# Head pairs, freed slots, spread norm weights and unread matmuls in a hybrid decoder layer on eight cores

## The chip, the cores and the metric

The kernel runs on all 8 cores of one Trainium2 chip, one program on different data, without exchange between the cores. The time is that of the slowest core, in device microseconds (us).

## What is computed

One layer of a hybrid decoder over 1024 tokens of width 1024, batch 1. Everything is float32.

```python
h = rms_norm(x, norm_in);  proj = h @ w_in            # split into the parts below
oa = dsa_attention(rms_norm(qa), rms_norm(ka), va, qi, ki, wi) * silu(za)   # 8 heads of 64
ob = rms_norm(hgrn2_recurrence(silu(qb), fb, ib, lb)) * silu(gb)            # 4 heads of 128
kc, vc = split(rms_norm(mem, norm_mem) @ w_mem_kv)                          # 256 memory tokens
oc = memory_attention(rms_norm(qc), rms_norm(kc), vc) * silu(zc)            # 4 heads of 128
merged = sum over n of sigmoid(gates[n]) * (branch[n] @ w_branch[n])        # branches oa, ob, oc
out = x + merged @ w_out
```

Branch A's indexer scores every earlier key, `score[t, s] = sum over heads of relu(qi . ki) * wi`, and keeps the 256 largest for each query; the attention runs over those with ALiBi slopes. Branch B is a gated recurrence, f = lb + (1 - lb) sigmoid(fb), S_t = diag(f_t) S_(t-1) + (1 - f_t) outer i_t.

## The kernel before

**Split of the work.** Core c owns the 128 queries of block c. Its x is shifted so that these are always the last of eight row tiles; earlier tiles that don't exist are zero and masked. Each core computes the keys and values of all 1024 rows (jobs `ki`, `fb`, `ka`, `va`, `ib`) and everything else for its own rows alone. So all cores run the same instructions.

**Products in three matmuls.** Each operand of a projection is split into a high part in a faster float format (fp32r) and a low part, the rest; `three` (L1151) issues hi*hi, hi*lo and lo*hi into the same PSUM tile. Below, a unit is one such triple.

**Weights.** `plan` cuts all weights into 97 chunks of 128x1024 (512 KB) in the order of use. A chunk is loaded by SP into a slot of `raw` (`load`, L448), its high part is copied to a slot of `w_hi` (`hi`, by ScalarE at L615 or VectorE at L854) and its low part, raw minus high, is written over raw (`lo`, by VectorE at L860 or POOL at L506). The sets `HI_DVE` and `LO_DVE` list VectorE's chunks: 47 of the high parts and 56 of the low ones. There are 7 slots of each kind. `places` gives each chunk the slot that is free earliest. A slot is free when the job that last uses it is done: SP's load and the `hi` wait on `proj_done`, which counts whole jobs. `SPLIT_AT` says at which step of the order ScalarE, VectorE and POOL place a chunk's split: the step of the job that frees its slot plus `LAG` (default 1), at least one before its first use. Every engine takes its instructions strictly in the written order, and at its step a split waits in the engine's queue with all behind it. On POOL the splits of a step stand ahead of that step's own work.

**Order.** `timeline` is a hand-written list of steps for all engines: `rows` a (normalize, transpose and split one of ten row tiles: the own, two of the memory, seven earlier ones), `job` (a projection: PE's product, and its reading by ScalarE or VectorE), and the steps of the branches. In `rows` a, ScalarE makes the sum of squares and the factor (`rms`, L624), VectorE scales by factor and norm weights (L835), PE transposes eight 128x128 tiles (`turn`, L1276), ScalarE writes the high part (L643) and VectorE the low part (L843). Projections over all rows wait for the last tile. PE doesn't only take jobs at their step: before each of its other steps `fill` (L1266) issues up to `FILL` units (half units for `va` and `ib`) of jobs ahead, if `may_start` and `is_split` allow. Four PSUM banks (`pj`) go around among the jobs; `BEFORE` lists the jobs whose readings a job must wait for. The two PSUM tiles `px` belong to the steps. `TOPK_AT` spreads the 32 rounds of top-k (max and match_replace, L901 and L902) over VectorE's steps.

**The start.** SP loads x tile 0, then the two norm weight rows, each broadcast from memory to 128 partitions (`load_gain`, L462), chunks and further tiles. In the list, later x tiles wait until a tile's buffer has been transposed (L458); all loads share SP's one queue.

**Branch A.** `ka` j projects the keys of heads 2j and 2j+1 for all rows; `kmean` and `kother` normalize them. `attend` h has PE transpose the probabilities of head h, issue the logits of head h+1 and the product with the values (L1462); VectorE masks the logits and takes the row minimum (L1017), ScalarE the exponential (L721); VectorE divides and gates into `oa` (L1133 to L1135).

**The tail.** After head 7, `bturn` 0 transposes all of `oa`, ScalarE and VectorE split it (L756, L1078), jobs `br` (0,0) and (0,1) project the two halves (12 matmuls each), VectorE multiplies with the gate and adds to `merged` (L960, L961). `mturn` transposes and splits half of `merged` (L813, L1140), jobs `wo` 0 and 1 take four k tiles each for both halves of the output, VectorE adds the residual (L967), SP stores (L486). Where the splits of the last chunks stand (chunk: step): 81 to 83 at job `ka` 3, 84 to 87 at `kmean` 3, 88 to 91 at `bturn` 0, 92 and 93 at `mturn` 0, 94 and 95 at job `wo` 0, 96 at `mturn` 1.

Row tiles and early jobs as PE's fills come out of the lists, in units:

```
step      before                    after
rows 0    qc 2                      qc 4
rows 1    qc 2                      qc 4
rows 2    qc 4                      -
rows 3    kc0 6                     kc0 6
rows 4    kc0 2, kc1 4              kc0 2, kc1 8, vc0 6
rows 5    kc1 4                     vc0 2, vc1 8, qi 1
rows 6    vc0 6                     qi 5
rows 7    vc0 2, vc1 8              -
rows 9    qi 5                      qi 2
```

## Time and profile before

| | us |
|---|---|
| median of 3 runs | 498.68 |
| the runs | 495.74, 498.68, 507.9 |
| profiled execution, span of the slowest core (7) | 498.0 |
| spans of the eight cores | 486.9 to 498.0 |
| PE busy, of that span | 432.7 |
| VectorE (DVE) busy | 376.1 |
| ScalarE (ACT) busy | 215.8 |
| POOL busy | 159.0 |

The span runs from the first to the last instruction of one profiled execution on that core; the runs are timed by themselves. For the profiled execution only the span is recorded, and what lies around it is not: the runs' median is 0.7 us above it. Busy times of PE are modelled at their ends, so a busy PE isn't PE at its best; the granted clock is 1.00 at 2.4 GHz and 0.50 at 1.2 GHz. All rows below are of core 7.

### The profile page before, as it was taken

The numbers are of one execution on the slowest core, as the hardware profiler recorded it, in microseconds if no ns is written. First come the engines' busy times: TensorE is split into PE (matmuls) and PEld (weight loads), VectorE is DVE, ScalarE is ACT, GpSimd is POOL, SyncE is SP. The second block draws the span as 40 slices with busy tenths as digits, with TensorE's granted clock in tenths as the row PEclk, the third lists the DMA queues.
The fourth block names the chain that finished last, engine by engine and source line by source line (L and its number), as shares of the span: only waits on it lengthen the run. The fifth ranks groups of instructions, "written<-read, shape, count | busy, mean of one in ns | idle before, by whom it ended". The sixth has DMA issues, their size and how long they took to land.

```text
span 498.0 us, 6021 instructions; the slowest of 8 cores (486.9 to 498.0 us)
## 1 busy us (share of the span) xinstructions
PE 432.7 (87%) x2348; PEld 371.2 (75%) x2348; DVE 376.1 (76%) x429; ACT 215.8 (43%) x281; POOL 159.0 (32%) x115
## 2 busy tenths in 40 slices
PE   0657986999899969999899999997999799968876
PEld 0445764887688859999788899985777678757654
DVE  1787888627588879999997979979536769493594
ACT  2364634332575856223125323343367266744310
POOL 1341604106110765523126463710111202052460
PEclk9987989989899998999999999999899999985579
DMA  8957427141114141020244054451061142360043
GB/s 173 336 168 255 139 81 281 49 162 50 43 42 168 44 170 42 1 86 0 86 170 168 5 191 145 170 170 42 1 221 74 43 157 97 118 241 21 5 165 126
DMA packets 16300, 58.63 MB, mean 118 GB/s; under 512 B 1936, under 2 KB 1936, under 8 KB 16272
## 3 DMA queue, kind: packets, MB, share of 16 engines
q1 hardware_dynamic: 16272, 58.25, 33.8%
q8 instruction: 19, 0.31, 0.3%
q14 instruction: 9, 0.07, 0.1%
...
## 4 chain that ended last, share of the span: by engine, by line
PE 43%; DVE 30%; DMA 11%; ACT 7%; issue 6%; SPq 1%; POOL 1%; ACTq 0%; DVEq 0%
PE pj L1152 11%; PE pj L1154 11%; PE pj L1153 11%; DMA raw<-in_w 9%; DVE w_hi L854 5%; DVE w_lo L860 4%; DVE score L902 4%; DVE m L901 4%; PE px L1462 3%; PE px L1276 3%; DMA gain_rows<-in_gains 2%; DVE bb L976 1%; ACT w_hi L615 1%; DVE bf L996 1%; PE px L1444 1%
## 5 line engine op out<-in xcount | busy, mean ns | idle before, releaser
L506 POOL TENSOR_TENSOR w_lo<-raw,w_hi 128x1024 fp32r<-128x1024 f32 x41 | 109.4, 2677 | 267.7 <-ACT w_hi L615 157.1
L1152 PE MATMUL pj<-w_hi,h_hi 128*128 128x256 f32 (+1 forms) x360 | 118.1, 328 | 9.0 <-DVE h_lo L843 4.9
L1153 PE MATMUL pj<-w_lo,h_hi 128*128 128x256 f32 (+1 forms) x360 | 115.1, 320 | 0.0
L1154 PE MATMUL pj<-w_hi,h_lo 128*128 128x256 f32 (+1 forms) x360 | 115.0, 320 | 0.0
L860 DVE TENSOR_TENSOR w_lo<-raw,w_hi 128x1024 fp32r<-128x1024 f32 x56 | 94.8, 1703 | 18.4 <-ACT w_hi L615 17.2
L1152 PEld LDWEIGHTS pj<-w_hi,h_hi 128*128 128x128 f32 x360 | 70.1, 195 | 15.5 <-DVE h_lo L843 5.3
L1154 PEld LDWEIGHTS pj<-w_hi,h_lo 128*128 128x128 f32 x360 | 70.1, 195 | 4.5
L1153 PEld LDWEIGHTS pj<-w_lo,h_hi 128*128 128x128 f32 x360 | 70.2, 195 | 4.0 <-issue 0.2
L615 ACT ACTIVATE w_hi<-raw 128x1024 fp32r<-128x1024 f32 x50 | 51.2, 1053 | 29.6 <-DMA raw<-in_w 29.5
L1152 PE MATMUL pj<-h_hi,w_hi 128*128 128x512 f32 x144 | 59.4, 413 | 1.6 <-POOL w_lo L506 1.6
L854 DVE CAST w_hi<-raw 128x1024 fp32r<-128x1024 f32 x47 | 50.1, 1072 | 10.1 <-DMA raw<-in_w 8.3
L1154 PE MATMUL pj<-h_hi,w_lo 128*128 128x512 f32 x144 | 57.3, 398 | 0.0
L1153 PE MATMUL pj<-h_lo,w_hi 128*128 128x512 f32 x144 | 57.3, 398 | 0.0
L901 DVE MAX8 m<-score 128x8 f32<-128x1024 f32 x32 | 39.1, 1221 | 0.5
L902 DVE MATCH_REPLACE8 score<-m,score 128x1024 f32<-128x1024 f32 x32 | 38.7, 1209 | 0.0
L1152 PEld LDWEIGHTS pj<-h_hi,w_hi 128*128 128x128 f32 x144 | 27.8, 193 | 8.4 <-issue 2.8
L1153 PEld LDWEIGHTS pj<-h_lo,w_hi 128*128 128x128 f32 x144 | 27.7, 193 | 6.4 <-issue 0.8
L1154 PEld LDWEIGHTS pj<-h_hi,w_lo 128*128 128x128 f32 x144 | 27.7, 193 | 6.1
L1276 PE MATMUL px<-ident,xt 128*128 128x128 f32 x80 | 13.0, 319 | 17.1 <-DVE xt L835 17.1
L1276 PEld LDWEIGHTS px<-ident,xt 128*128 128x128 f32 x80 | 11.2, 165 | 19.2 <-issue 11.6
L1462 PEld LDWEIGHTS px<-va,pr 128*128 128x128 f32 x128 | 20.3, 243 | 2.3 <-ACT pr L807 1.5
L1462 PE MATMUL px<-va,pr 128*128 128x65 f32 x128 | 20.0, 323 | 1.1 <-ACT pr L807 1.1
...
## 6 DMA issues: line engine op xcount, KB each, us to landing
raw<-in_w SPq DMA_DIRECT2D x97, 512.0 KB, 5.6
xt<-in_x SPq DMA_DIRECT2D x8, 512.0 KB, 6.9
gain_rows<-in_gains SPq DMA_DIRECT2D x2, 512.0 KB, 10.5
xt<-in_mem SPq DMA_DIRECT2D x2, 512.0 KB, 13.1
xo<-in_x SPq DMA_DIRECT2D x1, 512.0 KB, 4.3
...
```

Of the source, the lines that this page charges most:

```text
L506: pool.tensor_tensor(w_lo[:, RAW_AT[c], :], raw[:, RAW_AT[c], :], w_hi[:, HI_AT[c], :].bitcast(F32), ALU.subtract).then_inc(sem("w_lo_pool ...
L615: act.activation(w_hi[:, HI_AT[c], :], raw[:, RAW_AT[c], :], ACT.Copy).then_inc(sem("w_hi_act"), 1)
L854: dve.tensor_copy(w_hi[:, HI_AT[c], :], raw[:, RAW_AT[c], :]).then_inc(sem("w_hi_dve"), 1)
L860: dve.tensor_tensor(w_lo[:, RAW_AT[c], :], raw[:, RAW_AT[c], :], w_hi[:, HI_AT[c], :].bitcast(F32), ALU.subtract).then_inc(sem("w_lo_dve"), 1)
L901: link(dve.max(m8[:], score[:]))
L902: link(dve.match_replace(score[:], m8[:], score[:], TAKEN))
L976: link(dve.tensor_tensor_scan(b[:], reset[:], b[:], 0.0, ALU.mult, ALU.add))
L1152: pe.matmul(o, a_hi, b_hi, start=first, stop=False)
L1153: pe.matmul(o, a_hi, b_lo, start=False, stop=False)
L1154: return pe.matmul(o, a_lo, b_hi, start=False, stop=last)
L1276: last = pe.transpose(dst[:, i * P:(i + 1) * P], src[:, i * P:(i + 1) * P], ident[:])
L1462: last = pe.matmul(px[h % 2][:, 0:A_DIM + 1], pt[h % 2][:, i * P:(i + 1) * P], va[:, i, h, :], start=i == 0, stop=i == NT - 1)
```

## The change

1. **Norm weights.** One DMA brings both rows (8 KB) to one partition. PE multiplies a row of ones with them, four matmuls of 128x512 into `pj`, VectorE copies the two tiles to `gain_rows`. PE waits for both copies before its first projection.
2. **Slots freed by parts.** A chunk's slot is free when the matmuls that use the chunk are done (`parts_done`, `bra_half`, `y_half`), not the whole job.
3. **More slots.** Once the last projection over all rows (`ka` 3) is done, columns 0 to 511 of `h_hi` and `h_lo` serve as four more slots (chunks 84 to 87 and 95, 96).
4. **Head pairs.** `aturn` i transposes and splits heads 2i and 2i+1 as soon as they are done; job `bra` projects both halves of the output pair by pair, in two banks. In `fill` its units lie: four in front of head 5's transposition, two in front of head 7's, two behind `aturn` 3. Gate and merge go by halves, and `mturn` 0 waits for the first.
5. **Unread matmuls.** `warm` issues bfloat16 matmuls of 512 columns that nobody reads, 22 in all, at seven places from head 7 on.
6. **Orders.** `HI_DVE` has 42 chunks, `LO_DVE` 53; `LAG`, `FILL`, `TOPK_AT` and `timeline` are written anew, with values for nearly every step; `ib` and `va` come in other orders; POOL's splits of a step stand behind its own work. The last splits (chunk: step) now: 81 to 87 at `aturn` 1, 88 to 91 at `kmean` 3, 92 to 95 at `aturn` 2, 96 at job `wo` 0. High parts of chunks 0 to 10 by VectorE: all before; 0, 1, 4, 8, 10 after.

```diff
--- before.py
+++ after.py
...
+WARM = {("exp", 7): 3, ("pt", 7): 3, ("aturn", 3): 4, ("bra", 3): 3, ("mturn", 0): 3, ("wo", 0): 4, ("wo", 1): 2}
...
+        ("job", "br", (2, 1)), ("qaturn",), ("job", "ka", 0), ("kmean", 0), ("kother", 0), ("attend", -1),
+        ("job", "ka", 1), ("attend", 0), ("job", "gate", (1, 0)), ("kmean", 1), ("kother", 1), ("attend", 1),
+        ("job", "br", (1, 0)), ("attend", 2), ("job", "ka", 2), ("aturn", 0), ("kmean", 2), ("kother", 2),
+        ("job", "gate", (1, 1)), ("attend", 3), ("job", "br", (1, 1)), ("attend", 4), ("aturn", 1), ("job", "ka", 3),
+        ("kmean", 3), ("job", "gate", (0, 0)), ("kother", 3), ("attend", 5), ("attend", 6), ("job", "gate", (0, 1)),
+        ("aturn", 2), ("attend", 7), ("aturn", 3), ("job", "bra", 0), ("mturn", 0), ("job", "wo", 0), ("mturn", 1),
...
+        elif kind == "bra":
+            return [((kind, hf, k), ("w_branch", 0, BR_A), range(k, k + 2), [(hf * HALF, hf * HALF + HALF)])
+                    for k in range(0, NH, 2) for hf in range(2)]
...
+    freed, FREED_BY, parts = [], {}, 0
+    for j, (kind, n) in enumerate(JOBS):
+        for i, c in enumerate(USES[j]):
+            if LAST_USER[c] != j:
+                continue
+            freed.append(c)
+            if i == len(USES[j]) - 1:
+                FREED_BY[c] = ("proj_done", j + 1)
+            elif kind == "bra" and i == len(USES[j]) - 2:
+                FREED_BY[c] = ("bra_half", 1)
+            elif (kind, n, i) == ("wo", 1, 1):
+                FREED_BY[c] = ("y_half", 1)
+            else:
+                parts += 1
+                FREED_BY[c] = ("parts_done", parts)
+    FREED_NO = {c: n for n, c in enumerate(freed)}
+
+    last_of_h = max(j for j, (kind, _) in enumerate(JOBS) if kind in TWO_BANKS or kind in ("va", "ib"))
+
     def places(n):
 
 
         free, place, after = [(-1, i) for i in range(n)], [], []
+        free += [(FREED_NO[USES[last_of_h][-1]], n + i) for i in range(KT // 2)]
         for c in range(NCH):
             at, i = min(free)
-            free[free.index((at, i))] = (LAST_USER[c], i)
+            assert i < n or len(CHUNKS[c][2]) == 2
+            free[free.index((at, i))] = (FREED_NO[c], i)
             place.append(i)
-            after.append(max([at] + after[-1:]))
+            after.append(freed[at] if at >= 0 else -1)
...
+        h_lo_at = (cur[0] + 31) // 32 * 32
         h_lo = sb("h_lo", [P, KT, S], F32R)
+        cur[0] = h_lo_at
+        h_raw = sb("h_raw", [P, KT, S])
...
+        def part_of(ring, rest, slot, cols):
+            if slot < RING:
+                return ring[:, slot, cols]
+            k, c0 = divmod(cols.start, HALF)
+            assert cols.stop <= k * HALF + HALF
...
             def load(c):
                 if RAW_AFTER[c] >= 0:
-
-                    sp.wait_ge(sem("proj_done"), RAW_AFTER[c] + 1)
-                sp.dma_start(raw[:, RAW_AT[c], :], w[c]).then_inc(sem(f"raw_in{RAW_AT[c]}"), 16)
+                    sp.wait_ge(*freed_by(RAW_AFTER[c]))
+                src = w[c] if RAW_AT[c] < RAW else w[c].rearrange("p (i n) -> p i n", i=2)
...
-            def load_gain(i):
-
-                sp.dma_start(gain_rows[i][:], gains_in[i:i + 1, :].broadcast_to([P, D])).then_inc(sem(f"gain_in{i}"), 16)
-
+            sp.dma_start(gains[:], gains_in).then_inc(sem("gains_in"), 16)
             load_rows(0)
-            load_gain(0)
             load(0)
             load(1)
-            load_gain(1)
...
-                        if RAW_AFTER[c] == JOB[step[1:]]:
+                        if LAST_USER[RAW_AFTER[c]] == JOB[step[1:]]:
...
             for at, step in enumerate(TL):
-                for c in chunks_at(at):
-                    lo(c)
...
+                for c in chunks_at(at):
+                    lo(c)
...
+                elif step[0] == "aturn":
+                    i = step[1]
+                    act.wait_ge(sem("a_turned"), i + 1)
+                    if i == 0:
+                        act.wait_ge(*read("br", (BR_C, 1)))
+                    act.activation(br_hi[0][:, i, :], px[0][:, HALF:HALF + P], ACT.Copy).then_inc(sem("a_high"), 1)
...
+            def spread_gain(i):
+                dve.wait_ge(sem("gain_spread"), i + 1)
+                dve.tensor_copy(gain_rows[i][:], pj[:, i * D:(i + 1) * D]).then_inc(sem("gain_rows"), 1)
+
+            spread_gain(0)
+            dve.wait_ge(sem("gain_rows"), 1)
             scale(0)
+            spread_gain(1)
+            dve.wait_ge(sem("gain_rows"), 2)
...
+                elif kind == "bra":
+                    for hf in range(2):
+                        m, p = merged[:, HALVES[hf]], ps[:, HALVES[hf]]
+                        dve.wait_ge(*((sem("proj_done"), j + 1) if hf else (sem("bra_half"), 1)))
+                        dve.wait_ge(*read("gate", (BR_A, hf)))
+                        g = gt[GATE_NO[(BR_A, hf)] % 2]
+                        link(dve.scalar_tensor_tensor(out=g[:], in0=g[:], scalar=1.0, in1=p, op0=ALU.add, op1=ALU.mult))
+                        last = dve.tensor_tensor(m, m, g[:], ALU.add)
+                        last.then_inc(done if hf else sem("merged_half"), 1)
...
+                if kind == "bra":
+                    for k in range(NH):
+                        warm(("bra", k))
+                        pe.wait_ge(sem("a_low"), k + 1)
+                        for hf in range(2):
+                            c = USES[j][k // 2 * 2 + hf]
+                            pe.wait_ge(*low_part(c))
+                            w = slice(k % 2 * HALF, (k % 2 + 1) * HALF)
+                            last = three(ps[:, HALVES[hf]], br_hi[0][:, k, :], br_lo[0][:, k, :], hi_part(c, w),
+                                         lo_part(c, w), k == 0, k == NH - 1)
+                            if k % 2:
+                                last.then_inc(freed_by(c)[0], 1)
+                            yield
+                    return
...
+                        elif i == kt - 1 and LAST_USER[c] == j:
+                            last.then_inc(sem("parts_done"), 1)
...
+            pe.wait_ge(sem("ones_row"), 1)
+            pe.wait_ge(sem("gains_in"), 16)
+            for i in range(2):
+                for b in range(2):
+                    at = i * D + b * HALF
+                    last = pe.matmul(pj[:, at:at + HALF], ones_row[:], gains[:, at:at + HALF], start=True, stop=True)
+                last.then_inc(sem("gain_spread"), 1)
...
+            def warm(at):
+
+                n = WARM.get(at, 0)
+                if n:
+                    pe.wait_ge(sem("a_out"), A_HEADS - 1)
+                for _ in range(n):
+                    pe.matmul(px[0][:, 0:HALF], reset[:, 0:P], reset[:, 0:HALF], start=True, stop=True)
+
...
+                elif kind == "aturn":
+                    fill(filling("aturn", step))
+                    i = step[1]
+                    warm(step)
+                    pe.wait_ge(sem("a_out"), 2 * i + 2)
+                    after_aturns()
+                    pe.wait_ge(sem("a_krms"), sum(s[0] == "kmean" for s in TL[:at]))
+                    turn(px[0][:, HALF:HALF + P], oa[:, i * P:(i + 1) * P], 1).then_inc(sem("a_turned"), 1)
```

## Rows read from the trace of the kernel before

**Rows 1.** The page: busy us by engine; shares of the chain by engine.

```profile
PE 432.7 (87%) x2348; PEld 371.2 (75%) x2348; DVE 376.1 (76%) x429; ACT 215.8 (43%) x281; POOL 159.0 (32%) x115
...
PE 43%; DVE 30%; DMA 11%; ACT 7%; issue 6%; SPq 1%; POOL 1%; ACTq 0%; DVEq 0%
```

**Rows 2.** By stage: window, length, busy us (instructions) per engine, clock, DMA share, GB/s.

```profile
0.00:87.50 87.50, 55.43 (x234) 44.06 (x234) 62.40 (x68) 39.69 (x72) 28.31 (x42) 0.92 0.65 206
87.50:200.00 112.50, 105.70 (x530) 90.31 (x531) 82.86 (x93) 59.33 (x65) 37.82 (x17) 0.94 0.24 84
200.00:336.00 136.00, 132.49 (x976) 125.18 (x976) 124.65 (x144) 46.23 (x75) 55.83 (x42) 1.00 0.30 109
336.00:440.00 104.00, 94.69 (x445) 75.60 (x444) 70.68 (x90) 57.51 (x56) 16.30 (x8) 0.97 0.29 102
440.00:463.30 23.30, 19.98 (x86) 17.58 (x84) 11.59 (x16) 7.45 (x8) 7.37 (x3) 0.58 0.23 91
463.30:498.00 34.70, 24.36 (x84) 18.51 (x84) 23.93 (x21) 5.57 (x7) 13.36 (x5) 0.79 0.30 106
```

**Rows 3.** Timeline, 0 to 20 us: start, length, instruction, [idle before, releaser].

```profile
6.59 0.20 ACT L619 ACTIVATE ssq<-ssq 128x1 f32<-128x1 f32 x1
...
9.98 1.28 DVE L835 SCALAR_TENSOR_TENSOR xt<-xt,ssq,gain_rows 128x1024 f32<-128x1024 f32 x1 [9.98 <-DMA gain_rows<-in_gains]
...
18.24 0.80 PE L1152 MATMUL pj<-w_hi,h_hi 128*128 128x512 f32 x1 [4.89 <-DVE h_lo L843]
```

**Rows 4.** The chain that ended last, to 90 us: start, length, what.

```profile
39.02 9.44 DMA raw<-in_w
48.48 2.41 DVE w_hi L854
...
74.07 6.20 DMA raw<-in_w
...
86.20 1.15 DVE h_lo L843
```

**Rows 5.** Groups: busy us, mean ns | idle before; last, DMA issues with us to landing.

```profile
L506 POOL TENSOR_TENSOR w_lo<-raw,w_hi 128x1024 fp32r<-128x1024 f32 x41 | 109.4, 2677 | 267.7 <-ACT w_hi L615 157.1 <-DVE w_hi L854 110.5
L860 DVE TENSOR_TENSOR w_lo<-raw,w_hi 128x1024 fp32r<-128x1024 f32 x56 | 94.8, 1703 | 18.4 <-ACT w_hi L615 17.2
L615 ACT ACTIVATE w_hi<-raw 128x1024 fp32r<-128x1024 f32 x50 | 51.2, 1053 | 29.6 <-DMA raw<-in_w 29.5
L1444 PE MATMUL px<-ta,ones_mean_a 128*128 128x512 f32 x16 | 8.7, 670 | 4.2 <-DVE q_high L1108 3.3 <-DVE oa L1135 0.9
...
raw<-in_w SPq DMA_DIRECT2D x97, 512.0 KB, 5.6
```

**Rows 6.** Timeline of DVE, 437 to 446 us.

```profile
437.38 2.73 DVE L1121 CAST k_twice<-ta 64x1024 fp32r<-64x1024 f32 x1
440.14 3.27 DVE L1122 TENSOR_TENSOR k_low<-ta,k_twice 64x1024 fp32r<-64x1024 f32 x1
443.42 0.69 DVE L1121 CAST k_twice<-ta 64x1024 fp32r<-64x1024 f32 x1
444.15 1.22 DVE L1122 TENSOR_TENSOR k_low<-ta,k_twice 64x1024 fp32r<-64x1024 f32 x1
```

**Rows 7.** Timeline of the tail, PE and DVE, 463 to 498 us.

```profile
464.13 1.11 PE L1276 MATMUL px<-ident,oa 128*128 128x128 f32 x4 [0.84 <-DVE oa L1135]
...
476.21 0.66 PE L1276 MATMUL px<-ident,merged 128*128 128x128 f32 x4 [1.71 <-DVE merged L961]
478.57 0.76 PE L1152 MATMUL pj<-w_hi,m_hi 128*128 128x512 f32 x1 [1.70 <-DVE m_lo L1140]
...
487.03 0.60 PE L1276 MATMUL px<-ident,merged 128*128 128x128 f32 x4
489.10 0.50 PE L1152 MATMUL pj<-w_hi,m_hi 128*128 128x512 f32 x1 [1.47 <-DVE m_lo L1140]
...
494.87 0.69 DVE L967 SCALAR_TENSOR_TENSOR xo<-pj,xo 128x512 f32<-128x512 f32 x1 [1.65 <-PE pj L1154]
```

More of the change, by code:

```diff
@@ L134, in timeline @@
[L134 to L139 removed]
+        ("rows", 0), ("mask", 0), ("rows", 1), ("rows", 2), ("rows", 3), ("job", "qc", 0), ("mask", 1), ("rows", 4),
@@ L322, in hybrid_layer @@
         vcn = sb("vcn", [P, NTM, WID])
+        cur[0] = relu_at
+        gains = sb("gains", [1, 2 * D])
+        ones_row = sb("ones_row", [1, P])
         cur[0] = c_at
@@ L392, in read, with read_all @@
             return (sem("read_act" if a else "read_dve"), sum((k in READ_BY_ACT) == a for k, _ in JOBS[:j + 1]))
+        def read_all(kind, half=None):
+            return max(read(k, n) for k, n in JOBS if k == kind and half in (None, n[0]))
         def tanh_done(kind, n):
@@ L423, in lo_by_dve, with hi_part, lo_part, all_of @@
             return c in LO_DVE
+        def part_of(ring, rest, slot, cols):
[3 more added lines that the diff above has]
+            assert cols.stop <= k * HALF + HALF
+            return rest[:, 2 * (slot - RING) + k, c0:c0 + cols.stop - cols.start]
+        def hi_part(c, cols):
+            return part_of(w_hi, h_hi, HI_AT[c], cols)
+        def lo_part(c, cols):
+            return part_of(w_lo, h_lo, RAW_AT[c], cols)
+        def all_of(ring, rest, slot):
+            if slot < RING:
+                return ring[:, slot, :]
+            return rest[:, 2 * (slot - RING):2 * (slot - RING) + 2, 0:HALF]
+        def hi_of(c):
+            return all_of(w_hi, h_hi, HI_AT[c])
+        def lo_of(c):
+            return all_of(w_lo, h_lo, RAW_AT[c])
+        def raw_of(c):
+            return all_of(raw, h_raw, RAW_AT[c])
+        def freed_by(c):
+            name, count = FREED_BY[c]
+            return (sem(name), count)
         def loaded(c):
@@ L1169, in project @@
                             w = slice(k * P, (k + 1) * P)
-                            last = three(ps[:, HALVES[hf]], w_hi[:, HI_AT[c], w], w_lo[:, RAW_AT[c], w],
+                            last = three(ps[:, HALVES[hf]], hi_part(c, w), lo_part(c, w),
                                          h_hi[:, k, HALVES[hf]], h_lo[:, k, HALVES[hf]], k == 0, k == KT - 1)
@@ L1236, in may_start @@
                     return ("bturn", n[0]) in seen
+                if kind == "bra":
+                    return ("aturn", 0) in seen
                 if kind == "wo":
@@ L1249, in is_split @@
                     return True
+                if kind == "bra":
+                    return ("aturn", i // 2) in seen and SPLIT_AT[USES[j][i // 4 * 2 + i % 2]] < now[0]
                 steps = NH if kind == "br" else KT * (2 if kind in TWO_BANKS else 1)
@@ L1467, in _ @@
                     fill(filling("mturn", step))
-                    pe.wait_ge(*read("br", (BR_A, hf)))
+                    warm(step)
+                    pe.wait_ge(*(read("bra", 0) if hf else (sem("merged_half"), 1)))
                     turn(px[1][:, HALVES[hf]], merged[:, HALVES[hf]], 4).then_inc(sem("m_turned"), 1)
```

167 lines of the change are left out of this document (95 added, 72 removed), and 19 rows, old and new, of tables (LAG, TOPK_AT).

## The prediction

> **What bounds the kernel now.** I read the page first: its busy shares, and the shares of the chain. TensorE is busy 432.7 of 498.0 us and holds 43% of the chain that ended last, VectorE 30%, DMA 11% [rows 1]. Then one table by stage [rows 2]; its six windows add up to the span:
>
> - 0 to 87.5 us, the norm and transposition of the ten row tiles. PE is busy 55.4 of 87.5 us: 32 us idle. VectorE 62.4.
> - 87.5 to 200, memory attention, indexer, decays: PE idle 6.8, clock 0.94.
> - 200 to 336, branch B's levels and the value projections: PE idle 3.5 of 136, clock 1.00, VectorE 124.7. This stage is full on both engines.
> - 336 to 440, the first five heads of branch A: PE idle 9.3, clock 0.97.
> - 440 to 463.3, the last three heads: PE idle 3.3, but the clock is 0.58.
> - 463.3 to 498, branch A's projection, merge and output: PE idle 10.3, clock 0.79.
>
> So the recoverable time is at the two ends: 32 us idle in front; behind 440 us, 13.6 us idle and (1-0.58)x23.3 + (1-0.79)x34.7 = 17 us of slow clock. In the middle there is nearly none. Next the timeline of the first 20 us [rows 3] and the chain to 90 us [rows 4], to see what each early wait ends on; the groups for the prices of a split [rows 5]; and the timeline of the tail [rows 6, 7].
>
> **The change, part by part.**
>
> *Norm weights.* Now two broadcast DMAs of 512 KB bring them. The scale factor of row tile 0 is ready at 6.8 us, but the scaling starts at 9.98, on the gain DMA [rows 3]. After: one 8 KB DMA, four fp32 matmuls 128x512 and two VectorE copies. An fp32 matmul of that size is two records of 0.67 us mean [rows 5]; four cost 8x0.67 = 5.4 us, and the first two 2.7. With the DMA landed by about 4 us (an estimate: it stands ahead of the x tile, whose factor is ready at 6.8 us after a landing and three ScalarE steps) the first half is spread by 6.7, copied by 8.0 (a copy of 1024 columns taken as the scaling itself, 1.28), so tile 0 is scaled 2 us earlier; the second spread holds PE until 9.5, before it is needed. Two broadcasts less also leave the first weight chunks 1 MB of queue, at 206 GB/s [rows 2] up to 5 us. The second copy and two more VectorE splits in front of h_lo take 1.3 back. The first projection, now at 18.24 [rows 3], comes 0 to 5 us earlier; I take 3.
>
> *Slots freed by parts, and the new order of the rows.* Two chunk waits lie on the chain. At 39.02 VectorE's splits of chunks 7 to 10 wait 9.44 us for their DMA; it then does four of them, and the next scaling starts at 50.9, behind w_hi. At 74.07 chunks 15 to 18, which need vc's slots, land after 6.20 us, and the last h_lo, which frees every projection over all rows, waits behind their splits in VectorE's queue until 86.20 [rows 4]. After, qc is projected wholly in row steps 0 and 1 (three steps before), each of its chunks frees its slot alone, ScalarE instead of VectorE makes the high parts 2, 3, 5, 6, 7 and 9, and vc 1 ends in row step 5 instead of 7, so that chunks 15 to 18 can be on their way during three row tiles. SP's queue limits it: the loads of 7 to 10 still stand behind the x tile that waits for the fourth transposition, and those of 11 to 14 are now ahead of x tile 9. Bounds: nothing, or the two waits whole and the start, 9.4+6.2+3 = 18.6 us; a loss if the larger fills (16 units of three matmuls in row step 4, where 6 stood) keep transpositions back, 10 units more x 3 x 0.24 = 7 us. I take 7 beside the 3 of the start.
>
> *87.5 to 336 us.* VectorE makes 42 high parts instead of 47 and 53 low parts instead of 56; POOL 44 low parts instead of 41. At 1.70 us mean for a low part on VectorE [rows 5] and less for a high part, that is some 10 us off VectorE over the kernel. PE has 10.3 us idle here in all; matmuls are as many. POOL's splits now stand behind a step's own POOL work, which takes up to one split, 2.7 us, out of each decay or level that had one ahead. I take 3 (from +10 of gain to 8 of loss).
> Why the mean is 1.70: in rows 6 the same cast takes 2.73 us at 437.38 and 0.69 at 443.42, the same low part 3.27 at 440.14 and 1.22 at 444.15; the long ones lie beside a POOL split, which takes 2.68 us [rows 5]. The Trainium skill, "SBUF — State Buffer", Who interferes with whom, has VectorE instructions with two SBUF inputs, and copies in a two-port mode, locked out for the whole of a GpSimd instruction; the trace agrees, and by that rule each low part moved to POOL can stretch one on VectorE by up to 2.7 us, 3 of them by 8 us, which speaks against this part of the change.
>
> *Branch A by head pairs.* Each pair is transposed (1 of 4 transposes), split and projected as soon as its heads are done; br(0,0) and br(0,1), 24 matmuls behind the last head, become `bra`, of which six remain there. Six of its eight units lie in the gaps of heads 5 and 7. Added: three more small ScalarE and VectorE steps, which lie beside the heads.
>
> *Four more slots, from h_hi and h_lo once ka 3 is projected.* 20 chunks are used after ka 3. Before, 9 of them are split in the steps behind the last head; after, one (chunk 96). The low parts no longer lie between the merge and the output. New price: chunks 92 to 95 are split at `aturn` 2, ahead of the last head's output on VectorE: 3 high and 4 low parts, at most 4x1.70+3x1.1 = 10 us, beside the last head's chain, 8 us at its half clock (23.3 us for three heads [rows 2]). I charge 1.
>
> *Unread matmuls.* 22, of 512 columns; at 0.24 us (24 in 5.8 from 489.10 to 494.87 [rows 7]) 5.3 us, at half clock 10.6. They stand in waits: the one for the last head's output is 0.84 us (before 464.13 [rows 7]) against four of them, so up to 0.9 sticks out; I take 0.5.
>
> *The tail, term by term,* from 463.3: output 0.8, warm 0.5, transposition 0.3, high and low part with hand-offs 0.8, three matmuls of the first half 1.3 to 1.65, gate and merge 1.4, transposition to m_lo 2.4 (476.21 to 478.57), wo 0 5.8 at full clock (8.5 measured, 478.57 to 487.03; I take 7), the gap before wo 1 2.1, wo 1 5.8, from there 3.1 (494.87 to 498.0) [rows 7]: 25.7 against 34.7. Less 1 for the splits: 8 saved. Bounds: 10.5 with full clock, 1 with half clock to the end.
> The clock is 0.58 in 440 to 463.3 though PE is busy 20.0 of 23.3 us [rows 2]; there are only narrow matmuls there. The Trainium skill, "TensorE: Matmul & The Clock Gate", Part 1, says the gate follows recent activity of PE; by that rule the unread matmuls hold full clock and the tail is 24.2, while the row shows that a busy record alone doesn't, which would leave 33.
>
> *336 to 463.3.* 12.6 us idle and (1-0.58)x23.3+0.03x104 = 13 us of slow clock could go. The k chain before head 6 was stretched by POOL's splits by 2.73+3.27-0.69-1.22 = 4.1 us [rows 6]; after, only one POOL split stands before it. Against it: bra's 18 matmuls (4 us) move in here, and five chunks of the new slots are split at `aturn` 1, ahead of ScalarE's squares of ka 3; their DMA, 5.6 us median [rows 5], starts when ka 3 ends, which comes one head earlier. I take 7 (16 of gain to 6 of loss).
>
> Sum: 3+7+3+7+8 = 28. 498.0-28 = 470.0 of span. The three times shown are 498.68 (median), 495.74 and 507.9; the span is 0.7 below the median, so the forecast is **470.7 us**.
>
> **Rivals.**
>
> *Only the tail gains.* For it: the front waits on DMA and on SP's queue, which keeps its order; 16 units in one row step hold the transpositions back. Against: two waits of 15.6 us end on what is now freed earlier. Start 3, tail 8, heads 2: 498.7-13 = 486 us.
>
> *PE only trades waits.* PE is 87% busy [rows 1], the middle is full, and small losses in each stage use up the tail's 8: 495 us, within 2%.
>
> *Splits parked ahead of the work that frees them: slower.* ScalarE and VectorE take orders strictly in turn. From the lists: before, 10 chunks stand at a step ahead of the job that frees their slot (at `bounds`, `state`, `attend` -1 and 2); after, 21 (at `level` 6, va (0,4), `kmean` 2, `aturn` 1, `kmean` 3). Where PE has not run ahead, ScalarE waits a landing and does up to four splits before it reads the bank or squares that PE needs: 5.6+4x1.05+2.7 = 12.5 us [rows 5] (1.05 is ScalarE's high part), less some 6 of cover. Five places x 6.5 = 32 us against 28: about 503 us. It decides from four and a half uncovered places on. Against it: by the fills, gate (1,1), ka 3 and most of gate (0,0) are projected one step or more ahead of those places.
>
> *Both ends come out full.* All of the start and its two waits, full clock behind 440 us: 18.6+3+14+10.5 = 46: 452.6 us. For it: the idle is really there. Against: VectorE has 62 of 87.5 us of work in front.
>
> **How the numbers follow.** Forecast 0.58, only the tail 0.15, trade 0.10, slower rival 0.05, both ends 0.12. Its terms' bounds lie 27 us below the sum and 48 above; as they won't all be met together, I take half and a quarter of that as its own range: 457 to 483. The range is 453 to 490 us: with the low rival near its edge, it leaves out half of the low rival (0.06), the slower one and most of the trade (0.12). Two per cent is about what a measurement of this kernel can tell from no change; faster than 488.7 us: 0.58+0.12+ most of "only the tail" = 0.82; within 2%: 0.13; slower by more: 0.05.
>
> **What would show it.** Scaling of tile 0 at 7.5 to 8.5 us, first projection near 15; the chain's DMA wait at 39 us short, and the last h_lo near 77; PE idle below 25 us before it; the middle unchanged in length within 5 us; at 4 us of the last output no w_lo; from it to the end 24 to 27 us, with a clock over 0.85 in that stretch; ScalarE waiting for raw at `aturn` 1 less than 4 us. I am wrong if the last h_lo stays beyond 84 us, or the tail's clock stays near 0.79 and it takes over 30 us, or ScalarE's waits for raw (29.5 us before) double.

## The result and the profile after

| | before | after |
|---|---|---|
| median of 4 runs, us | 497.61 | 458.38 |
| lowest and highest | 495.74, 507.9 | 456.52, 459.82 |
| profiled: span of the slowest core | 498.0 (core 7) | 456.0 (core 1) |
| ratio, 95% interval | | 0.9211 (0.9156 to 0.9266) |

The kernel is 7.9% faster, where the forecast was 470.7 us of 498.68 (5.6%). The time lies inside the range, 12 us below the forecast.

The page of after, busy us by engine and the chain's shares by engine, answers to [rows 1]:

```profile
PE 423.7 (93%) x2378; PEld 359.9 (79%) x2378; DVE 333.8 (73%) x426; ACT 220.3 (48%) x288; POOL 158.3 (35%) x119
...
PE 73%; DVE 12%; DMA 7%; ACT 4%; issue 2%; SPq 2%; DVEq 0%; ACTq 0%
```

PE holds 73% of the chain (43% before), and VectorE has lost 42.3 us of busy time, not the 10 that the prediction took off it. The next view is the table by stage, with the columns of [rows 2], cut at events that exist in both kernels: the transposition behind the rows, the first index step, the state product, the first mean of `ka`, the last head's reciprocal, the end.

```profile
0.00:77.10 77.10, 59.86 (x251) 45.25 (x252) 53.24 (x59) 46.76 (x80) 27.36 (x39) 0.96 0.72 226
...
108.40:225.10 116.70, 116.70 (x746) 105.96 (x745) 97.98 (x137) 61.72 (x75) 31.28 (x31) 1.00 0.26 83
225.10:318.10 93.00, 92.50 (x627) 85.18 (x626) 84.66 (x104) 33.91 (x49) 47.34 (x30) 1.00 0.40 129
318.10:433.00 114.90, 106.31 (x512) 85.31 (x511) 76.18 (x96) 63.66 (x64) 33.59 (x13) 0.93 0.41 133
433.00:456.00 23.00, 17.97 (x79) 12.11 (x77) 7.00 (x13) 1.47 (x3) 2.40 (x1) 1.00 0.06 24
```

Before's two ends are in [rows 2] (0 to 87.5, 463.3 to 498). Its stretch between the same middle events, then after's:

```profile
87.50:347.40 259.90, 246.36 (x1539) 221.91 (x1539) 218.59 (x257) 109.73 (x144) 93.95 (x59) 0.97 0.26 96
```

```profile
77.10:318.10 241.00, 239.53 (x1540) 217.19 (x1539) 197.33 (x259) 108.39 (x143) 94.95 (x67) 1.00 0.32 101
```

| stage, slowest core | before | after | saved | forecast |
|---|---|---|---|---|
| rows | 87.5 | 77.1 | 10.4 | 10 |
| middle | 259.9 | 241.0 | 18.9 | 3 |
| heads | 115.9 | 114.9 | 1.0 | 7 |
| tail | 34.7 | 23.0 | 11.7 | 8 |

The middle has as many matmuls (1539, 1540) and saves most. PE's idle there fell from 13.5 to 1.5 us, which is 12.0; the clock rose from 0.97 to 1.00, 0.03x259.9 = 7.8. That is 19.8 for 18.9 measured. The forecast cut before's middle at 336 us, 11.4 us earlier than this table. PE idles 3.2 us in that piece, so at least 18.9-3.2 = 15.7 of the saving lie in the stretch that the forecast gave 3.

The start, as in [rows 3]:

```profile
2.76 7.16 PE L1417 MATMUL pj<-gains,ones_row 1*128 1x512 f32 x8 [2.76 <-DMA gains<-in_gains]
...
16.27 0.76 PE L1264 MATMUL pj<-w_hi,h_hi 128*128 128x512 f32 x1 [4.45 <-DVE h_lo L935]
```
```profile
6.55 1.23 DVE L955 COPY gain_rows<-pj 128x1024 f32<-128x1024 f32 x1 [6.55 <-PE pj L1417]
8.21 1.29 DVE L927 SCALAR_TENSOR_TENSOR xt<-xt,ssq,gain_rows 128x1024 f32<-128x1024 f32 x1 [0.44 <-ACT ssq L710]
...
74.30 1.22 DVE L935 TENSOR_TENSOR h_lo<-px,h_hi 128x1024 fp32r<-128x1024 f32 x1
```

Tile 0 is scaled 1.8 us earlier, the first projection starts 2.0 earlier, the last h_lo 11.9 earlier. PE's wait for scaled rows, before and after, and ScalarE's wait for weights after (in total, times, longest):

```profile
PE px L1276 <- DVE xt L835: 17.1, 4, 11.4
...
PE px L1409 <- DVE xt L927: 4.3, 2, 2.7
...
ACT w_hi L706 <- DMA raw<-in_w: 34.1, 19, 9.5
```

The tail on PE, answering to [rows 7]:

```profile
434.84 0.50 PE L1264 MATMUL pj<-h_hi,br_hi 128*128 128x512 f32 x1
...
437.31 0.66 PE L1409 MATMUL px<-ident,merged 128*128 128x128 f32 x4
...
439.43 0.50 PE L1264 MATMUL pj<-w_hi,m_hi 128*128 128x512 f32 x1 [0.61 <-DVE m_lo L1252]
...
445.01 0.60 PE L1409 MATMUL px<-ident,merged 128*128 128x128 f32 x4
...
447.08 0.50 PE L1264 MATMUL pj<-w_hi,m_hi 128*128 128x512 f32 x1 [1.04 <-DVE m_lo L1252]
```

From the last head's reciprocal at 433.0 us there are 1.8 us to the first matmul, 2.5 to the merge's transposition, 2.1 to wo 0, 5.6 for it, 2.1 between, and 8.9 from wo 1's start to the end.

Some executions are disturbed, some cores at a lower granted clock: e1_gain_dma is therefore read by stage on its cores 0, 1, 4 and 5, e3_late_split2 on cores 0 to 3, and e1_seven_slots has one time and no interval.

### The profile page after: what moved, and what is told of

It reads as the page before. It is cut to its first block, busy times and chain, and to the rows that moved or that the text cites. A ratio compares the mean times of both kernels' runs of the same rounds, so it can differ in the third digit from the quotient of the medians.

```text
span 456.0 us, 6091 instructions; the slowest of 8 cores (447.1 to 456.0 us)
## 1 busy us (share of the span) xinstructions
PE 423.7 (93%) x2378; PEld 359.9 (79%) x2378; DVE 333.8 (73%) x426; ACT 220.3 (48%) x288; POOL 158.3 (35%) x119
## 3 DMA queue, kind: packets, MB, share of 16 engines
q1 hardware_dynamic: 16754, 57.21, 39.3%
## 4 chain that ended last, share of the span: by engine, by line
PE 73%; DVE 12%; DMA 7%; ACT 4%; issue 2%; SPq 2%; DVEq 0%; ACTq 0%
PE pj L1264 20%; PE pj L1266 19%; PE pj L1265 19%; DMA raw<-in_w 5%; PE px L1409 3%; DMA h_raw<-in_w 2%; PE px L1631 2%; DVE w_lo L951 2%; PE px L1456 2%; PE px L1586 1%; DVE score L1000 1%; DVE m L999 1%; DVE w_hi L945 1%; DVE xt L927 1%; DVE k_low L1229 1%
## 5 line engine op out<-in xcount | busy, mean ns | idle before, releaser
L598 POOL TENSOR_TENSOR w_lo<-raw,w_hi 128x1024 fp32r<-128x1024 f32 x43 | 111.5, 2612 | 180.6 <-DVE w_hi L945 137.9
L1264 PE MATMUL pj<-w_hi,h_hi 128*128 128x256 f32 (+1 forms) x358 | 116.0, 324 | 6.1 <-DVE h_lo L935 4.5
L1265 PE MATMUL pj<-w_lo,h_hi 128*128 128x256 f32 (+1 forms) x358 | 113.4, 317 | 0.0
L1266 PE MATMUL pj<-w_hi,h_lo 128*128 128x256 f32 (+1 forms) x358 | 113.3, 317 | 0.0
L1264 PEld LDWEIGHTS pj<-w_hi,h_hi 128*128 128x128 f32 x358 | 68.9, 192 | 11.7 <-issue 5.1
L951 DVE TENSOR_TENSOR w_lo<-raw,w_hi 128x1024 fp32r<-128x1024 f32 x48 | 66.3, 1397 | 10.7 <-ACT w_hi L706 9.8
L706 ACT ACTIVATE w_hi<-raw 128x1024 fp32r<-128x1024 f32 x51 | 52.5, 1056 | 37.6 <-DMA raw<-in_w 34.1
L1000 DVE MATCH_REPLACE8 score<-m,score 128x1024 f32<-128x1024 f32 x32 | 38.7, 1209 | 0.0
L945 DVE CAST w_hi<-raw 128x1024 fp32r<-128x1024 f32 x40 | 29.8, 753 | 3.2 <-DMA raw<-in_w 3.0
L634 POOL TENSOR_TENSOR bd<-bd,bk 128x896 f32<-128x896 f32 x4 | 8.9, 2230 | 51.6 <-ACT bd L808 51.6
L812 ACT ACTIVATE pr<-pr,amin 128x1024 f32<-128x1024 f32 x8 | 9.2, 1149 | 22.0 <-DVE amin L1124 22.0
L1631 PEld LDWEIGHTS px<-va,pr 128*128 128x128 f32 x128 | 18.0, 219 | 2.2 <-ACT pr L895 1.6
L1631 PE MATMUL px<-va,pr 128*128 128x65 f32 x128 | 17.9, 301 | 0.7 <-ACT pr L895 0.7
```

The costliest lines, as they stand in the source:

```text
L598: pool.tensor_tensor(lo_of(c), raw_of(c), hi_of(c).bitcast(F32), ALU.subtract).then_inc(sem("w_lo_pool"), 1)
L706: act.activation(hi_of(c), raw_of(c), ACT.Copy).then_inc(sem("w_hi_act"), 1)
L812: act.activation(pr[h % 2][:], pr[h % 2][:], ACT.Exp, scale=-1.0, bias=amin[:, h % 2:h % 2 + 1]).then_inc(sem("a_exp"), 1)
L945: dve.tensor_copy(hi_of(c), raw_of(c)).then_inc(sem("w_hi_dve"), 1)
L951: dve.tensor_tensor(lo_of(c), raw_of(c), hi_of(c).bitcast(F32), ALU.subtract).then_inc(sem("w_lo_dve"), 1)
L1000: link(dve.match_replace(score[:], m8[:], score[:], TAKEN))
```

## The experiments

Between equal events, a stage that an edit doesn't touch comes out mostly within 0.5 us of after's, at most 0.8 off. So each run is read by the medians over its cores, in us; "middle 1" is from the rows to the first index step, "2" from there to the state product, "3" from there to `kmean` 0. The ratio is to the kernel before, measured beside it; differences in us between versions are taken from the ratios (of 497.6 us) or, where said, from the spans.

| run | rows | middle 1 | 2 | 3 | heads | tail | time | ratio |
|---|---|---|---|---|---|---|---|---|
| before | 84.0 | 38.7 | 125.8 | 95.4 | 113.2 | 34.4 | 497.6 | 1 |
| after | 77.2 | 31.4 | 116.6 | 93.0 | 109.2 | 23.0 | 458.4 | 0.9211 |
| e1_gain_dma | 78.8 | 31.4 | 116.7 | 92.8 | 109.1 | 23.0 | 458.8 | 0.9217 |
| e1_no_warm | 77.1 | 31.4 | 116.6 | 93.2 | 108.9 | 25.8 | 458.4 | 0.9217 |
| e1_whole_jobs | 80.3 | 31.9 | 116.7 | 99.6 | 109.8 | 23.0 | 469.7 | 0.9443 |
| e1_seven_slots | 78.0 | 31.5 | 116.6 | 92.8 | 118.3 | 28.3 | 470.7 | none |
| e2_old_orders | 81.7 | 37.2 | 122.1 | 95.2 | 127.8 | 31.9 | 502.6 | 1.0067 |
| e2_old_sets | 85.6 | 39.2 | 122.3 | 107.4 | 126.0 | 23.0 | 509.9 | 1.0212 |
| e2_old_fill | 82.8 | 33.6 | 115.4 | 92.1 | 116.7 | 23.0 | 473.5 | 0.9497 |
| e3_late_split2 | 77.8 | 31.6 | 116.7 | 93.3 | 119.6 | 23.0 | 472.6 | 0.947 |
| e3_pairs_late | 77.2 | 31.5 | 116.7 | 93.0 | 120.9 | 38.3 | 482.7 | 0.9705 |
| e4_orders_only | 82.3 | 31.8 | 116.6 | 98.4 | 118.7 | 33.2 | 487.2 | 0.9786 |
| e4_before_no_pool | 82.2 | 36.0 | 116.7 | 105.2 | 106.8 | 31.6 | 487.1 | 0.9797 |
| e4_three_later | 77.7 | 31.6 | 116.7 | 93.3 | 112.9 | 23.0 | 461.3 | 0.9276 |

**One mechanism undone at a time, the rest as after.** The norm weights again by two broadcast DMAs (its spread and its copies removed):

```diff
-            sp.dma_start(gains[:], gains_in).then_inc(sem("gains_in"), 16)
...
+                sp.dma_start(gain_rows[i][:], gains_in[:, i * D:(i + 1) * D].broadcast_to([P, D])).then_inc(sem(f"gain_in{i}"), 16)
```

> The changed kernel with the norm weights again broadcast by two DMAs. Theory A (the sum's 3 us for the start): first projection 2 to 4 us later and the total 2 to 4 us longer, 460.5 to 462.5. Rival B (the row stage is bound by later chunks and the start is made good before cturn): total within 1 us of 458.4.

0.9217 (0.9111 to 0.9323) beside after's 0.9211. The rows take 1.6 us more on the four cores, and the time, with an interval of 5 us to either side, can't show that. On those cores the first projection starts at 15.4 to 16.2 us; with the spread it is 16.1 to 16.3 on all eight. So the spread doesn't bring it forward, and the 2.0 us that it comes earlier than before are not this edit's:

```profile
16.22 0.80 PE L1266 MATMUL pj<-w_hi,h_hi 128*128 128x512 f32 x1 [3.52 <-DVE h_lo L941]
```

This is core 0 of e1_gain_dma.

No unread matmuls:

```diff
-WARM = {("exp", 7): 3, ("pt", 7): 3, ("aturn", 3): 4, ("bra", 3): 3, ("mturn", 0): 3, ("wo", 0): 4, ("wo", 1): 2}
+WARM = {}
```

> The changed kernel without its 22 unread matmuls. Theory A (they hold TensorE's clock in the tail): the clock of the stretch from the last head's output to the end, near 1.00 after, falls to 0.8 or below and the time rises by 3 to 8 us over 458.4. Rival B (the projections themselves bring the clock back, and the matmuls only fill waits): within 1 us of 458.4, the tail at most 1 us shorter or longer.

0.9217 (0.9139 to 0.9295). The tail takes 2.8 us more, which neither expectation had, and the time does not move beyond its interval (3.9 us to either side). Without the unread matmuls the granted clock is at its lower level for some 5 to 13 us behind the last head's reciprocal, on every core; with them it is at the higher one on all eight. On this run's slowest core a projection's matmul still takes 0.63 us at 442.30 and 0.39 from 443.13 on; with the unread ones it is 0.39 from 435.18 on. They do lift the clock earlier; what that is worth, 2.8 us by the tail, is less than this measurement of the time can tell.

```profile
442.30 0.63 PE L1266 MATMUL pj<-w_hi,m_lo 128*128 128x512 f32 x1
...
443.13 0.39 PE L1265 MATMUL pj<-w_lo,m_hi 128*128 128x512 f32 x1
```

A slot is free only after the whole job that uses its chunk last:

```diff
-            name, count = FREED_BY[c]
-            return (sem(name), count)
+            return (sem("proj_done"), LAST_USER[c] + 1)
```

> The changed kernel with every slot freed by its whole job, as before; orders unchanged. Theory A (the middle, 77 to 318 us, gains by its orders and fills; parts only help the two ends of the row stage): 3 to 6 us over 458.4, nearly all of it before cturn. Rival B (freeing by parts is what keeps TensorE fed in the middle): 12 to 20 us over 458.4, with TensorE idle again between 77 and 318 us.

0.9443 (0.9343 to 0.9542), 11.5 us slower than after, nearer to rival B (12 to 20) than to theory A: rows 3.2, middle 3 6.6. ScalarE's wait for weights rises from 34.1 to 53.4 us:

```profile
ACT w_hi L705 <- DMA raw<-in_w: 53.4, 25, 14.1
```

I had expected it in the rows; the larger share lies in middle 3, among the value projections.

No extra slots from `h_hi` and `h_lo`:

```diff
-        free += [(FREED_NO[USES[last_of_h][-1]], n + i) for i in range(KT // 2)]
```

> The changed kernel without the four extra slots; the orders' lists unchanged. Theory A (the slots take the last splits off the tail): the tail from the last head's output grows by 3 to 8 us, total 462 to 467. Rival B (what the slots save in the tail, the wait for their five chunks at aturn 1, 10.3 us on the chain, costs in the heads): total within 2 us of 458.4, with the heads' stage shorter and the tail longer.

Heads 9.1 and tail 5.3 us longer: 14 us by the medians of the spans. The tail's part was expected (3 to 8), the larger one in the heads was not.

**The lists.** First all mechanisms with the lists of before (engines of the splits, `LAG`, `FILL`, `TOPK_AT`, timeline; the four `aturn` steps at their places among the heads, their fill 4).

> All mechanisms of the change (spread weights, slots by parts and eleven of them, head pairs, unread matmuls) with the old lists: LO_DVE, HI_DVE, LAG, FILL, TOPK_AT and timeline of the kernel before, only bturn 0 and the two br jobs replaced by the four aturn steps and bra. Theory A (the middle gains by the orders): the stages from index 0 to state take some 126 us as before, against 116.6 after, the row stage about 80, the tail 25 or less; total 475 to 483. Rival B (the mechanisms alone free the middle): index 0 to state 120 or less, total under 468.

1.0067 (1.0031 to 1.0102): not faster than before at all, where even the cautious expectation had 475 to 483 us. The mechanisms have no gain on the old lists. The heads are 14.6 us longer than before, and the tail, 31.9, has lost most of its gain.

Then single lists of before, the rest as after. The two sets that say which parts VectorE makes:

```diff
-LO_DVE = {0, 1, 2, 7, 8, 9, 12, 13, 14, 15, 16, 17, 18, 19, 20, 28, 29, 30, 31, 32, 33, 34, 35, 36, 37, 39, 41, 42,
...
+LO_DVE = {1, 3, 5, 6, 7, 8, 11, 12, 13, 14, 15, 17, 18, 19, 21, 22, 23, 25, 27, 28, 29, 30, 33, 36, 37, 39, 40, 42,
...
-HI_DVE = {0, 1, 4, 8, 10, 16, 17, 18, 20, 21, 24, 28, 35, 37, 39, 42, 45, 48, 52, 53, 56, 58, 59, 60, 62, 67, 68, 69,
...
+HI_DVE = {0, 1, 2, 3, 4, 5, 6, 7, 8, 9, 10, 11, 12, 13, 16, 18, 19, 21, 24, 25, 27, 29, 30, 33, 37, 43, 47, 50, 52,
```

> The changed kernel with HI_DVE and LO_DVE of before; every other list new. Theory A (VectorE's relief, some 10 us of splits, is what keeps TensorE fed): the row stage and index 0 to state each lose 3 us or more, total 465 to 475. Rival B (TensorE's fills cover the splits whoever makes them): the middle stays within 1 us of its 116.6, total under 463.

1.0212 (1.0184 to 1.024): 50 us are lost by this alone, more than the whole change gains and far more than I expected, with as many chunks and nearly as many parts on each engine. The groups of this kernel:

```profile
L952 DVE TENSOR_TENSOR w_lo<-raw,w_hi 128x1024 fp32r<-128x1024 f32 x54 | 86.9, 1620 | 20.1 <-ACT w_hi L707 19.0
L946 DVE CAST w_hi<-raw 128x1024 fp32r<-128x1024 f32 x43 | 50.1, 1172 | 5.0 <-DMA raw<-in_w 5.0
L1230 DVE TENSOR_TENSOR k_low<-ta,k_twice 64x1024 fp32r<-64x1024 f32 x8 | 13.9, 1741 | 0.3
```

and those of after:

```profile
L598 POOL TENSOR_TENSOR w_lo<-raw,w_hi 128x1024 fp32r<-128x1024 f32 x43 | 111.5, 2612 | 180.6 <-DVE w_hi L945 137.9 <-ACT w_hi L706 42.5
L951 DVE TENSOR_TENSOR w_lo<-raw,w_hi 128x1024 fp32r<-128x1024 f32 x48 | 66.3, 1397 | 10.7 <-ACT w_hi L706 9.8
...
L945 DVE CAST w_hi<-raw 128x1024 fp32r<-128x1024 f32 x40 | 29.8, 753 | 3.2 <-DMA raw<-in_w 3.0
L1229 DVE TENSOR_TENSOR k_low<-ta,k_twice 64x1024 fp32r<-64x1024 f32 x8 | 9.8, 1219 | 0.3
```

The same instruction has a mean of 1620 ns with one list and 1397 with the other, a cast 1172 and 753. (The sets are chunk numbers, and the chunks come partly in another order, so this isn't before's assignment itself; its means, 1703 and 1072, are near.) The fills of before:

```diff
-         ("rows", 0): 48, ("rows", 1): 41, ("rows", 2): 0, ("rows", 3): 48, ("rows", 4): 23, ("rows", 5): 11,
...
+         ("level", 6): 7, ("pt", 0): 16, ("pt", 1): 5, ("pt", 2): 1, ("pt", 3): 4, ("rows", 0): 2, ("rows", 1): 2,
```

> The changed kernel with FILL of before (aturn: 4); every other list new. Theory A (units projected ahead are what covers VectorE's and ScalarE's chains): TensorE is idle again in the row stage and the heads, total 468 to 485. Rival B (the order of the steps does it, the amounts matter little): within 4 us of 458.4.

0.9497 (0.9455 to 0.9538), 14 us, as expected: rows 5.6, middle 1 2.2, heads 7.5. The large fills do not keep the row tiles back: by the medians over the cores the ten scalings come at the same times with either fills, within 1.3 us. Some 4 of the 5.6 us lie behind the last of them.

**The rival of the early splits.** Chunks 83 to 91 are split at job `gate` (0,0), three steps behind `aturn` 1 and one behind `kmean` 3, where they are now:

```diff
-        ("ib", (1, 6)): -5, ("ib", (1, 7)): 1, ("ka", 0): 6, ("ka", 1): -8, ("ka", 2): 1, ("ka", 3): -28,
+        ("ib", (1, 6)): -5, ("ib", (1, 7)): 1, ("ka", 0): 6, ("ka", 1): -8, ("ka", 2): 1, ("ka", 3): 2,
```

> The changed kernel with the splits of chunks 83 to 87 moved from aturn 1 to the job gate (0,0), behind ScalarE's reading of ka 3 and kmean 3 (LAG of ka 3: 2), which takes 88 to 91 with them. Theory A (ScalarE parked on the new slots' DMA, 10.3 us on the chain, holds up the last key block): the heads' stage shrinks by 5 to 10 us and the total is 449 to 454. Rival B (the splits are missed elsewhere: gate (0,1) and bra wait for them, or VectorE's output of the last heads waits behind): within 2 us of 458.4 or above.

0.947 (0.9421 to 0.9519): 13 us slower, 10 of them in the heads. PE now waits for POOL:

```profile
PE pj L1264 <- POOL w_lo L598: 11.3, 2, 10.9
```

A finer version moves only chunks 85 to 87 from `aturn` 1 to `kmean` 3:

```diff
+        if 85 <= c <= 87:
+            at = TL.index(("kmean", 3))
         at = max([at] + SPLIT_AT[-1:])
```

> The changed kernel with only the splits of chunks 85 to 87 (bra's) moved from aturn 1 to kmean 3; 83 and 84 stay, and so do all others. Theory A (ScalarE stands at those chunks' DMA ahead of reading ka 3): ScalarE squares ka 3 some 3 us earlier and the total is 454 to 457. Rival B (the last chain needs them just as soon: bra's units stand ahead of logits 6): 458 or more.

0.9276 (0.9233 to 0.932): 3 us slower, in the heads (3.7). The step that I expected does happen: counted from each core's `kmean` 0, ScalarE reads `ka` 3 at 77.0 us here and at 79.8 in after (medians over the cores), 2.8 earlier. But the sixth head's output comes 5.3 later (99.6 for 94.3), since the units of `bra` ahead of that head's transposition now wait for the moved chunks' low parts. After's chain, ahead of reading `ka` 3, and PE in this kernel:

```profile
387.31 10.31 DMA h_raw<-in_w
```
```profile
411.99 0.77 PE L1266 MATMUL pj<-h_hi,br_hi 128*128 128x512 f32 x1 [5.46 <-DVE h_lo L953]
```

So the early splits do hold `ka` 3 up, by some 3 us, and cost more where they are later. That is rival B.

All `aturn` steps behind the last head, as the one turn of before:

```diff
-        ("aturn", 2), ("attend", 7), ("aturn", 3), ("job", "bra", 0), ("mturn", 0), ("job", "wo", 0), ("mturn", 1),
+        ("attend", 7), ("aturn", 0), ("aturn", 1), ("aturn", 2), ("aturn", 3), ("job", "bra", 0), ("mturn", 0), ("job", "wo", 0), ("mturn", 1),
```

> The changed kernel with the four aturn steps all behind attend 7, so that no pair is projected while the heads run. Theory A (projecting by pairs takes work off the tail): the tail grows by 5 to 10 us (three more transpositions with their splits, 18 matmuls more), the heads shrink by 0 to 3, total 462 to 468. Rival B (the work is only moved, since the gaps of the last heads are not idle): total within 2 us of 458.4.

0.9705 (0.9664 to 0.9747), 25 us slower: tail 15.3, where I expected 5 to 10, and heads 11.7, which I expected to shrink. The move also takes the splits of 92 to 95 behind the last head and the projection's 18 matmuls out of the heads' gaps, so this is the price of the whole arrangement, not of the pairs alone.

**Lists without mechanisms, and the old kernel without POOL.** The four undone edits together (broadcast, whole jobs, seven slots, no unread matmuls), with the new lists and the pairs:

> The changed kernel with four mechanisms undone at once: norm weights by two broadcasts, slots freed by whole jobs, seven slots, no unread matmuls. The new lists and the head pairs stay. Theory A (what each cost alone adds up): 11 us for the whole jobs, 14 for the seven slots, none for the other two, total 481 to 488, index 0 to state still 117 us. Rival B (the lists only work on the mechanisms that they were made for, as the mechanisms did not work on the old lists): over 495 us.

0.9786 (0.9725 to 0.9848), 29 us slower than after. Middle 2 is 116.6 us, after's value: that gain needs none of the four.

Last, the kernel before with one line changed, so that VectorE makes all low parts of the weights:

```diff
-LO_DVE = {1, 3, 5, 6, 7, 8, 11, 12, 13, 14, 15, 17, 18, 19, 21, 22, 23, 25, 27, 28, 29, 30, 33, 36, 37, 39, 40, 42,
...
+LO_DVE = set(range(97))
```

> The kernel before with all 97 low parts on VectorE, none on POOL; nothing else changed. Theory A (a VectorE split beside a POOL split waits for it, so that POOL's help is taken back): VectorE's low parts take 1.23 us mean instead of 1.70 and its high parts 0.69 instead of 1.07, its busy time stays within 8 us of 376.1 although it does 41 more, and the total is within 8 us of 498. Rival B (the long instructions have another cause): means stay above 1.5 us, VectorE is busy 430 us or more, total over 520.

```profile
L858 DVE TENSOR_TENSOR w_lo<-raw,w_hi 128x1024 fp32r<-128x1024 f32 x97 | 118.7, 1243 | 19.9 <-ACT w_hi L613 18.0
...
L852 DVE CAST w_hi<-raw 128x1024 fp32r<-128x1024 f32 x47 | 35.8, 761 | 8.6 <-DMA raw<-in_w 4.5 <-issue 3.9
```
```profile
PE 420.7 (87%) x2348; PEld 360.6 (75%) x2348; DVE 371.0 (77%) x470; ACT 216.2 (45%) x281; POOL 42.5 (9%) x74
```

0.9797 (0.9755 to 0.984): 41 more low parts on VectorE, and its busy time falls from 376.1 to 371.0 us, and the kernel is 2% faster, where I expected the time of before. The mean low part goes from 1703 to 1243 ns. Middle 2 falls to 116.7, after's value again, by another way. Middle 3 pays (105.2 for 95.4): there VectorE now has too much to do.

None of the versions beats after. After with no POOL splits at all, or with them only where VectorE is idle, wasn't tried, nor was the step order, `LAG` or `TOPK_AT` of before put back alone.

## Why the prediction was right, and where it wasn't

*The rows, 10.* Measured 10.4. Right in size, for partly other reasons. The chain's first wait for weights before, ahead of the two in [rows 4], and its waits in the rows after:

```profile
13.75 15.15 DMA raw<-in_w
```
```profile
6.65 15.13 DMA raw<-in_w
...
28.57 7.31 DMA raw<-in_w
```

The wait of 9.44 us is 7.31 now, and at 28.57 instead of 39.02, so it went less than it moved; the one of 6.20 is no longer on the chain. The longest, 15.15, the prediction doesn't name: it is as long as ever and begins 7.1 us earlier. PE's wait for scaled rows fell from 17.1 to 4.3. Undone alone, freeing by parts costs 3.2 of it (medians), the old fills 5.6, the old sets 8.4: these overlap, since before and after differ by 6.8 in the medians. The price I named for the large fills has the wrong sign. The start's 3 us, broadcast against spread, are 1.6 in the rows and nothing that the time can show; the first projection, which the term was about, isn't earlier by it at all, so that part of the hit is luck. The spread itself holds PE 7.16 us, where the sum had 5.4.

*87.5 to 336 us, 3 (from +10 to -8).* This is the step that failed: 18.9 us, outside its bounds. Its surplus of 15.9 is more than the 14 us by which the whole sum was short. The prediction called the stage "full on both engines" and took the engines' busy time for work. The view by line gives the shortest, median and longest of one, before and after (the second line of after: low parts in the new slots):

```profile
L860 DVE TENSOR_TENSOR w_lo<-raw,w_hi x56: 1203/1226/3343, 15.8 to 491.4; 128x1024 fp32r<-128x1024 f32 x56
```
```profile
L951 DVE TENSOR_TENSOR w_lo<-raw,w_hi x48: 1211/1225/3423, 11.9 to 427.7; 128x1024 fp32r<-128x1024 f32 x48
L951 DVE TENSOR_TENSOR h_lo<-h_raw,h_hi x5: 1210/1219/3391, 396.1 to 429.5; 128x1024 fp32r<-128x1024 f32 x5
```

Half of the low parts take 1.2 us in both kernels; before's mean of 1.70 comes from those that take up to 3.34. Above their medians (1.226 us, and 0.689 of a cast) before's 56 low parts cost 56x0.477 = 27 us and its 47 casts 47x0.383 = 18; after's 48 and 40 cost 48x0.172 = 8 and 40x0.067 = 3, and the five in the new slots 5x0.43 = 2: that is 32 of the 42.3 us that VectorE lost, and eight splits fewer are 7 more. I had read the stretch in [rows 6] and priced it for one place, the last keys, instead of the whole kernel. It stands in [rows 4] too: the prediction reads the 2.41 us at 48.48 as four splits, and it is one cast.

Counted from the timelines, with 0.2 us above the median as long: 27 of before's 103 VectorE splits are long, 10 of after's 95, 23 of 103 in e2_old_sets and 4 of 144 in e4_before_no_pool. Together they run over by 44.7, 13.2, 44.3 and 5.4 us. Each of them, on each of the eight cores, lies beside a POOL instruction, in the first three kernels mostly a split. One such pair of before:

```profile
28.96 2.86 POOL L506 TENSOR_TENSOR w_lo<-raw,w_hi 128x1024 fp32r<-128x1024 f32 x1 [6.31 <-DVE w_hi L854]
29.65 3.25 DVE L860 TENSOR_TENSOR w_lo<-raw,w_hi 128x1024 fp32r<-128x1024 f32 x1
```

The rule that I cited of the Trainium skill, "SBUF — State Buffer", Who interferes with whom, says what stretches them, and the traces agree: a mean of 1703 ns with POOL's splits in the kernel, 1243 without. My use of it failed: I counted parts moved to POOL (3 more, up to 8 us of loss), while what counts is which VectorE work lies beside them. POOL makes 44 low parts after and 41 before, at nearly the same price (2612 and 2677 ns), and the loss went down.

What is shown: the old sets cost 50 us and bring the long splits back, and 28 us of it lie in the middle (269.0 against 241.0 by the medians), more than the 19 that the change saves there; the old fills alone cost the middle nothing (241.2), whole jobs 7; taking POOL's weight splits away gives the old kernel 2% and after's length in middle 2. What is only argued: that overlap is all of the 50 us, since the long splits account for 31 more than in after. The engines of the high parts change in the same list, and e2_old_sets doesn't split it into high and low. The place of POOL's splits behind a step's own work was in no run put back.

*The heads, 7.* 1.0 on the slowest cores, 4.0 in the medians. The shorter k chain came (k_low 1219 ns in all eight), but the clock did not: 0.58 in 410 to 426 us, as in [rows 2] for 440 to 463.3. ("Only narrow matmuls" isn't quite so: 12 of the 84 that begin in before's stretch have 512 columns.) Four POOL splits run from 410.11 to 419.80, and a VectorE step that takes 0.22 us at each of the other heads takes ten times that beside them (a piece of the chain of after):

```profile
415.21 2.37 DVE oa L1242
```

Of the moved-in splits, ScalarE waits 34.1 us for weights in all (29.5 before), and at `aturn` 1 less than 1. The chain does run through their transfer (10.31 us, where the prediction took a landing of 5.6), and e4_three_later shows that they delay `ka` 3 by some 3 us.

*The tail, 8 of bounds 10.5 and 1.* 11.7, beyond the better bound. The terms held: 2.1 between the wo jobs and 8.9 from wo 1's start to the end are as worked out. wo 0 took 5.6 where I took 7, the steps ahead of it were 1.3 us shorter, and the 1 us for the splits at `aturn` 2 wasn't due: they ended at 430.8, 2.2 us before the last head's output.

The clock is 1.00 from 433.2 on (0.79 in the tail before). The Trainium skill, "TensorE: Matmul & The Clock Gate", Part 1, has the clock follow PE's recent activity; the trace agrees for the tail, 23.0 us where I had 24.2 by that rule. Of the 11.7 us saved the unread matmuls give 2.8: without them the tail is 25.8, nowhere near the 33 that I gave for no effect, as the clock also comes back during the projections alone, within 13.5 us on every core.

*The rivals.* "Only the tail gains" and "trades of waits" fell: the rows and the middle gave 29.3 of 42 us. "Splits ahead of their work" has the sign wrong: moved later they cost 13 and 3 us. "Both ends come out full" (452.6) is nearest in time but not in place: the ends gave 22 us, the middle the rest.

*Where the gain is from.* By the ratios, of 497.6 us: on the old lists the mechanisms lose 3.3, the new lists alone (pairs included) gain 10.6, both together gain 39.3. So about 39.3+3.3-10.6 = 32 us belong to neither (the head pairs are in both, so the two halves are not quite apart). A likely reason, not tested by itself: more slots and earlier frees only let weights arrive earlier; whether they are also split earlier, by an engine that isn't stretched just then, is in the lists.
